# Splitting, squaring and keeping the first two chunks of x one by one, with new static orders, in a decoder layer on eight cores

### Which function is being tuned?

```python
hn = rms_norm(h, attn_norm_g[l])
proj = hn @ w_in[l]
q_a, k_a, v_a, c_q, c_kv, k_r, q_m = jnp.split(proj, IN_SPLITS, axis=-1)
...
y_a = swa_sink_attention(q_a, k_a, v_a, positions, swa_sinks[l])
...
y_b = mla_causal_attention(q_nope, q_rope, k_nope, k_rope, v_b)
...
kv_m = (rms_norm(mem, mem_norm_g[l]) @ w_mem_kv[l]).reshape(b, m_len, 2, MEM_HEADS, MEM_HEAD_DIM)
...
y_m = memory_cross_attention(q_m, k_m, v_m)
h = h + jnp.concatenate([y_a, y_b, y_m], axis=-1) @ w_out[l]
fn = rms_norm(h, ffn_norm_g[l])
h = h + (jax.nn.silu(fn @ w_gate[l]) * (fn @ w_up[l])) @ w_down[l]
```

### Which lines change?

The pair of stages x_sq.0 and x_hi.0, and x_lo.0, which handled the first two chunks together, becomes first_hi, first_sq and first_lo, one of each per chunk. The square of 1,024 columns becomes two of 512; the remainder of chunk 0 waits for the square and the copy of chunk 0 alone, by two new semaphores, and GpSimd's first copy becomes two. Around this ORDER is rewritten for all three engines and down to the last listed slots, and so is LOAD_ORDER. The work of TensorE and the bytes loaded are the same.

```diff
@@ -94,41 +94,41 @@
...
-    slot.xs.0 slot.xs.1 slot.xs.2 slot.xs.3 slot.qa.0 slot.xs.4 slot.xs.5 slot.qa.1 slot.qa.2 slot.qa.3
-    slot.qa.4 slot.xs.6 slot.qa.5 slot.qa.6 slot.qa.7 sum.x.0 slot.xs.7 fold.kr slot.cm.0 fold.qa slot.cm.1
-    slot.cm.2 slot.cm.3 turn_v.0 sum.ckv.0 slot.cm.4 slot.cm.5 sum.q_a.0 slot.cm.6 slot.cm.7 turn_c.0 sum.k_a.0
-    fold.cm turn_c.1 turn_c.2 turn_c.3 sum.k_r.0 scores.0 slot.uk.0 sum.c_q.0 sum.q_m.0 turn.0 swap.0 scores.1
-    values.0 sum.k_n0.1 slot.uq.0 slot.uq.1 fold.uq turn.1 values.1 sum.q_n.0 slot.o0.0 sum.q_r.0 slot.o0.1
...
+    slot.xs.0 slot.xs.1 slot.xs.2 slot.xs.3 slot.xs.4 slot.qa.0 slot.xs.5 slot.qa.1 slot.qa.2 slot.xs.6
+    slot.qa.3 slot.qa.4 slot.qa.5 slot.qa.6 slot.qa.7 sum.x.0 slot.xs.7 slot.cm.0 fold.kr slot.cm.1 turn_v.0
+    fold.qa slot.cm.2 slot.cm.3 sum.ckv.0 slot.cm.4 slot.cm.5 sum.q_a.0 slot.cm.6 slot.cm.7 sum.k_a.0 turn_c.0
+    fold.cm turn_c.1 turn_c.2 turn_c.3 scores.0 sum.k_r.0 slot.uk.0 sum.c_q.0 swap.0 sum.q_m.0 turn.0 scores.1
+    sum.k_n0.1 slot.uq.0 values.0 slot.uq.1 fold.uq turn.1 sum.q_n.0 values.1 slot.o1.0 sum.q_r.0 slot.o0.0
...
-    hi.xs.0.0 x_sq.0 x_hi.0 hi.xs.0.1 hi.xs.0.2 hi.xs.1.0 hi.xs.0.3 x_sq.1 x_hi.1 x_hi.2 hi.xs.1.1 x_sq.2
-    hi.xs.2.0 hi.xs.2.1 x_hi.3 x_sq.3 hi.xs.3.0 x_hi.4 hi.xs.3.1 x_sq.4 hi.xs.4.0 hi.xs.4.1 x_sq.5 hi.xs.5.0
...
-    lo.xs.0.0 x_lo.0 lo.xs.0.1 lo.xs.0.2 lo.xs.1.0 lo.xs.0.3 x_lo.1 lo.xs.1.1 x_add.1 x_lo.2 x_add.2 lo.xs.2.0
-    lo.xs.2.1 own.0 x_add.3 x_lo.3 lo.xs.3.0 own.1 lo.xs.3.1 x_lo.4 x_add.4 lo.xs.4.0 lo.xs.4.1 x_lo.5 lo.xs.5.0
...
+    first_hi.0 hi.xs.0.1 first_sq.0 first_hi.1 hi.xs.0.0 first_sq.1 hi.xs.0.3 hi.xs.0.2 x_sq.1 hi.xs.1.0 x_hi.1
+    x_sq.2 x_hi.2 hi.xs.1.1 hi.xs.2.0 x_hi.3 hi.xs.2.1 x_sq.3 hi.xs.3.0 x_hi.4 x_sq.4 hi.xs.3.1 hi.xs.4.0
...
+    first_lo.0 lo.xs.0.0 lo.xs.0.1 first_lo.1 lo.xs.0.2 lo.xs.0.3 lo.xs.1.0 x_lo.1 x_add.1 x_lo.2 lo.xs.1.1
+    own.0 x_add.2 lo.xs.2.0 lo.xs.2.1 lo.xs.3.0 x_lo.3 lo.xs.3.1 x_lo.4 lo.xs.4.0 x_add.3 lo.xs.4.1 x_lo.5
...
 
@@ -158,11 +158,11 @@
 PIECES = {0: 4, NS - 3: 4, NS - 2: 4, NS - 1: 6}
 
 LOAD_ORDER = """
-    gains first.0 piece.0 piece.1 first.1 piece.2 piece.3 xs.1 x.1 x.2 qa.0 xs.2 x.3 xs.6 xs.3 qa.2 x.4 xs.5
-    xs.4 qa.1 x.5 smalls qa.7 x.6 cm.1 qa.3 cm.6 qa.4 x.7 xs.7 cm.3 qa.6 qa.5 uk.0 cm.2 o1.0 cm.0 uq.1 cm.4
-    gu0.0 o1.2 cm.5 o0.7 cm.7 mem.0 uq.0 o0.6 o1.7 o0.5 o0.3 o1.3 o0.0 uv.0 o1.4 gu0.1 o1.1 causal mem.1 m.6
-    o0.2 o0.1 mem.2 gu0.2 m.1 mem.3 m.0 gu0.3 m.3 m.2 m.5 m.7 gu0.4 o0.4 gu0.5 gu0.6 mem.4 m.4 mem.5 gu0.7 gu1.0
-    gu1.1 mem.6 mem.7 o1.6 o1.5
+    gains first.0 piece.0 piece.1 first.1 piece.2 piece.3 x.1 xs.1 x.2 qa.0 xs.2 x.3 xs.3 xs.4 smalls x.4 xs.7
+    xs.5 qa.7 x.5 qa.2 xs.6 qa.3 qa.1 x.6 x.7 qa.6 qa.5 cm.6 qa.4 cm.2 cm.0 cm.3 cm.1 o1.0 uk.0 o1.2 cm.4 cm.5
+    cm.7 o1.1 gu0.0 uq.1 mem.2 uq.0 o0.2 m.7 mem.1 uv.0 o0.6 o0.5 o0.1 o1.3 o1.7 mem.3 gu0.1 mem.0 causal o0.0
+    m.1 o0.3 m.0 gu0.2 m.6 gu0.3 o0.7 gu0.4 m.2 o1.4 gu0.5 o0.4 m.3 mem.4 m.4 gu0.6 mem.5 gu0.7 mem.6 gu1.0 m.5
+    mem.7 o1.5 gu1.1 o1.6
 """
 
 
@@ -451,6 +451,7 @@
         mem_hi_done, mem_split, mem_squared, mem_summed = (sem("mem_hi_done"), sem("mem_split"), sem("mem_squared"),
                                                            sem("mem_summed"))
         kept, c_squared, c_summed = sem("kept"), sem("c_squared"), sem("c_summed")
+        first_kept, first_squared = sem("first_kept"), sem("first_squared")
         scores_done, max_ready, exp_done, p_ready, turned, pt_ready, values_done = (
             sem("scores_done"), sem("max_ready"), sem("exp_done"), sem("p_ready"), sem("turned"), sem("pt_ready"),
             sem("values_done"))
@@ -1062,27 +1063,25 @@
                         act.wait_ge(mem_summed, i - 1)
                     src = mem_raw[:, mem_at(2 * i):mem_at(2 * i) + 2].rearrange("p c q -> p (c q)")
                     A.activation((msq if i else msum)[:], src, ACT.Square).then_inc(mem_squared, 1)
+                elif stage == "first_hi":
+                    act.wait_ge(gain_in, 16)
+                    act.wait_ge(x_first[i], 16)
+                    A.activation(xg_hi[:, i], x_sb[:, i], ACT.Copy,
+                                 scale=gain[:, G_ATT + i:G_ATT + i + 1]).then_inc(xg_hi_done, 1)
+                elif stage == "first_sq":
+                    act.wait_ge(x_first[i], 16)
+                    A.activation(xsum[:, i * S:(i + 1) * S], x_sb[:, i], ACT.Square).then_inc(x_squared if i else first_squared, 1)
                 elif stage == "x_hi":
-                    if i == 0:
-                        act.wait_ge(gain_in, 16)
-                    else:
-                        act.wait_ge(x_in[i], 16)
+                    act.wait_ge(x_in[i], 16)
                     for c in (2 * i, 2 * i + 1):
-                        if i == 0:
-                            act.wait_ge(x_first[c], 16)
                         A.activation(xg_hi[:, x_at(c)], x_sb[:, x_at(c)], ACT.Copy,
                                      scale=gain[:, G_ATT + c:G_ATT + c + 1]).then_inc(xg_hi_done, 1)
                 elif stage == "x_sq":
-                    if i:
-                        act.wait_ge(x_in[i], 16)
-                    else:
-                        act.wait_ge(x_first[0], 16)
-                        act.wait_ge(x_first[1], 16)
+                    act.wait_ge(x_in[i], 16)
                     if i >= 3:
                         act.wait_ge(x_summed, i - 2)
-                    dst = xsq[:, i % 2] if i else xsum[:]
                     src = x_sb[:, x_at(2 * i):x_at(2 * i) + 2].rearrange("p c q -> p (c q)")
-                    A.activation(dst, src, ACT.Square).then_inc(x_squared, 1)
+                    A.activation(xsq[:, i % 2], src, ACT.Square).then_inc(x_squared, 1)
                 elif stage == "c_sq":
                     act.wait_ge(evac_done, EVAC_AT[f"ckv{i}"])
                     if i == 0:
@@ -1388,6 +1387,12 @@
                     if i > 1:
                         dve.wait_ge(c_summed, i - 1)
                     V.tensor_tensor(csum[:], csum[:], csq[:], ALU.add).then_inc(c_summed, 1)
+                elif stage == "first_lo":
+                    dve.wait_ge(x_squared if i else first_squared, 1)
+                    dve.wait_ge(kept if i else first_kept, 1)
+                    dve.wait_ge(xg_hi_done, i + 1)
+                    V.scalar_tensor_tensor(xg_lo[:, i], x_sb[:, i], gain[:, G_ATT + i:G_ATT + i + 1],
+                                           xg_hi[:, i].bitcast(F32), ALU.mult, ALU.subtract).then_inc(xg_done, 1)
                 elif stage == "x_lo":
                     dve.wait_ge(x_squared, i + 1)
                     dve.wait_ge(kept, i + 1)
@@ -1537,12 +1542,11 @@
             ins.then_inc(consts_made, 1)
 
 
-            for j in range(KC // 2):
-                if j:
-                    pool.wait_ge(x_in[j], 16)
-                else:
-                    pool.wait_ge(x_first[0], 16)
-                    pool.wait_ge(x_first[1], 16)
+            for c, done in enumerate((first_kept, kept)):
+                pool.wait_ge(x_first[c], 16)
+                G.tensor_copy(hT[:, c], x_sb[:, c, OWN]).then_inc(done, 1)
+            for j in range(1, KC // 2):
+                pool.wait_ge(x_in[j], 16)
                 G.tensor_copy(hT[:, 2 * j:2 * j + 2], x_sb[:, x_at(2 * j):x_at(2 * j) + 2, OWN]).then_inc(kept, 1)
     return nc
```

More of the change, by code:

```diff
@@ L102 @@
-    slot.o1.0 swap.1 sum.k_n1.1 scores.2 scores.3 slot.o0.2 slot.o1.1 slot.o0.3 slot.o1.2 turn.2 turn.3 mix.0
-    slot.o1.3 slot.uv.0 slot.m.0 slot.m.1 slot.m.2 slot.o1.4 slot.o0.4 slot.m.3 slot.m.4 slot.m.5 slot.m.6
-    slot.o0.5 sum.mem.0 slot.m.7 sum.k_m.0 sum.k_m.1 scores.4 slot.o1.5 scores.5 turn.4 turn.5 values.4 values.5
-    slot.o0.6 slot.o1.6 slot.o0.7 slot.o1.7 fold.o0 fold.o1 slot.gu0.0 slot.gu0.1 slot.gu0.2 sum.h.1
-    hi.xs.0.0 x_sq.0 x_hi.0 hi.xs.0.1 hi.xs.0.2 hi.xs.1.0 hi.xs.0.3 x_sq.1 x_hi.1 x_hi.2 hi.xs.1.1 x_sq.2
@@ L118 @@
-    copy_turned.5 y.2 lift.o0 lift.o1 sq.h.0 sq.h.1 rstd.h
-    lo.xs.0.0 x_lo.0 lo.xs.0.1 lo.xs.0.2 lo.xs.1.0 lo.xs.0.3 x_lo.1 lo.xs.1.1 x_add.1 x_lo.2 x_add.2 lo.xs.2.0
-    lo.xs.2.1 own.0 x_add.3 x_lo.3 lo.xs.3.0 own.1 lo.xs.3.1 x_lo.4 x_add.4 lo.xs.4.0 lo.xs.4.1 x_lo.5 lo.xs.5.0
-    x_add.5 lo.xs.5.1 x_lo.6 x_add.6 lo.xs.6.0 own.2 x_lo.7 lo.xs.6.1 setup.0 x_add.7 own.3 x_add.8 lo.xs.7.1
-    lo.xs.7.0 evac.ckv2 evac.ckv0 evac.ckv1 evac.va evac.ka angles.0 c_add.1 c_add.2 take.q_a evac.ckv3 c_add.3
@@ L124 @@
[L124 to L128, removed]
@@ L129 @@
-    lo.m.4.1 m_add.6 mem_lo.10 lo.m.5.0 m_add.7 mem_lo.11 lo.m.5.1 mem_lo.12 lo.m.6.0 mem_lo.13 lo.m.6.1
-    lo.m.7.0 m_add.8 mem_lo.14 mem_lo.15 lo.m.7.1 evac.mk1 evac.mk2 evac.mk3 evac.mk0 evac.mv0 evac.mv1 soft.4
-    soft.5 p_norm.4 p_norm.5 h.0 h.1 h.2 h.3 tree.h.0
+    slot.xs.0 slot.xs.1 slot.xs.2 slot.xs.3 slot.xs.4 slot.qa.0 slot.xs.5 slot.qa.1 slot.qa.2 slot.xs.6
```

(32 more changed lines are left out.)

### Where does the old version spend its time?

How to read it: one execution, slowest core, us unless ns; L and a number is a source line. 1 busy time by engine, 2 the same in 40 slices (tenths; PEclk the granted TensorE clock), 3 DMA queues, 4 the chain that set the end, 5 groups by cost and what they waited for, 6 DMA issues and landing times.

```text
span 623.4 us, 7189 instructions; the slowest of 8 cores (617.8 to 623.4 us)
## 1 busy us (share of the span) xinstructions
PE 497.7 (80%) x2480; PEld 253.1 (41%) x2480; DVE 142.7 (23%) x269; ACT 124.1 (20%) x214; POOL 7.8 (1%) x28
## 2 busy tenths in 40 slices
PE   2999989897999999899999766666576756567657
PEld 1877554363258786433333222121121211135334
DVE  2564425664253564130000000000000000000000
ACT  3544225643344453120010000000000000000000
POOL 2100000000000000000000000000000000000000
PEclk9999999998899999699999999999989999998999
DMA  7799999999899865899999999999999999999997
GB/s 222 224 320 325 345 338 327 339 339 333 306 297 314 308 258 214 293 320 344 345 343 345 327 335 342 340 342 348 316 336 342 337 346 343 320 343 343 326 348 225
DMA packets 32577, 198.81 MB, mean 319 GB/s; under 512 B 4256, under 2 KB 5408, under 8 KB 10656
## 3 DMA queue, kind: packets, MB, share of 16 engines
q1 hardware_dynamic: 32400, 198.24, 94.3%
q10 hardware_dynamic: 144, 0.13, 0.1%
HBM read 197.83 MB, written 0.52 MB: 318 GB/s over the span
## 4 chain that ended last, share of the span: by engine, by line
PE 37%; SPq 35%; DMA 20%; issue 3%; ACT 2%; DVE 2%; ACTq 0%; DVEq 0%
SPq L578 33%; PE bank L781 16%; DMA raw<-w_down 9%; DMA raw<-w_own 8%; PE bank L653 3%; PE bank L654 3%; PE bank L655 3%; SPq L581 2%; DMA x_sb<-xT 2%; PE bank L692 1%; PE bank L693 1%; PE bank L694 1%; PE bank L891 1%; DMA raw<-w_x 1%; PE bank L805 1%
## 5 line engine op out<-in xcount | busy, mean ns | idle before, releaser
L781 PE MATMUL bank<-raw,hg 128*64 128x512 f32 x704 | 163.6, 602 | 46.4 <-DMA raw<-w_gate_up 43.5
L781 PEld LDWEIGHTS bank<-raw,hg 128*64 128x64 f32 x704 | 50.3, 137 | 151.4 <-issue 151.3
L805 PE MATMUL bank<-raw,hid 128*64 128x256 f32 x352 | 46.1, 395 | 21.2 <-DMA raw<-w_down 20.9
L781 PE MATMUL bank<-raw,hid 128*64 128x512 f32 x176 | 42.8, 601 | 25.0 <-DMA raw<-w_down 25.0
L1363 DVE TENSOR_TENSOR w_lo<-raw,w_hi 128x1024 fp32r<-128x1024 f32 (+3 forms) x36 | 37.6, 1046 | 51.4 <-ACT w_hi L1049 51.2
L1160 ACT ACTIVATE lifted<-bank 128x512 f32<-128x512 f32 (+1 forms) x17 | 10.0, 590 | 183.9 <-PE bank L781 182.5
L653 PE MATMUL bank<-xg_hi,w_hi 128*128 128x512 f32 (+1 forms) x96 | 35.1, 366 | 13.9 <-DVE xg_lo L1396 12.0
L805 PEld LDWEIGHTS bank<-raw,hid 128*64 128x64 f32 x352 | 29.4, 140 | 38.0 <-issue 31.9
L1049 ACT ACTIVATE w_hi<-raw 128x1024 fp32r<-128x1024 f32 (+3 forms) x36 | 33.4, 936 | 55.4 <-PE bank L721 25.4
L654 PE MATMUL bank<-xg_lo,w_hi 128*128 128x512 f32 (+1 forms) x96 | 34.6, 360 | 0.0
L655 PE MATMUL bank<-xg_hi,w_lo 128*128 128x512 f32 (+1 forms) x96 | 34.6, 360 | 0.0
(11 more groups left out here) (223 smaller groups left out, 489.7 us busy)
## 6 DMA issues: line engine op xcount, KB each, us to landing
raw<-w_gate_up SPq DMA_DIRECT2D x88, 1024.0 KB, 32.5
raw<-w_down SPq DMA_DIRECT2D x41, 1024.0 KB, 33.7
raw<-w_own SPq DMA_DIRECT2D x16, 1024.0 KB, 18.1
raw<-w_out SPq DMA_DIRECT2D x16, 1024.0 KB, 20.2
raw<-w_mem SPq DMA_DIRECT2D x8, 1024.0 KB, 10.4
raw<-w_x SPq DMA_DIRECT2D x7, 832.0 KB, 11.5
x_sb<-xT SPq DMA_DIRECT2D x7, 512.0 KB, 9.7
raw<-w_down SPq DMA_DIRECT2D x10, 256.0 KB, 22.1
```

Source lines behind the costliest of these rows:

```text
L781: last = mm(bank[BANK[name]][half * T:(half + 1) * T, 0:width], x[:, c], w[:, o:o + width], start=c == 2 * parts[0], stop=c == 2 * parts[- ...
L805: last = mm(bank[b][half * T:(half + 1) * T, LEFT], hid[:, c], w[:, o:o + BLK // 2], start=c == 0, stop=c == FB * BC - 1)
```

### How fast was the old version?

| | before |
|---|---|
| median of 2 runs | 626.48 us (625.12 to 627.83) |
| the profiled execution's own time | 625.13 us |
| its span on the slowest core | 623.4 us (cores: 617.8 to 623.4) |
| PE, PEld, DVE, ACT busy | 80%, 41%, 23%, 20% |
| DMA of the main queue | 198.24 MB, 94.3% of 16 engines' span |
| mean rate | 319 GB/s |

### What happened to the run time?

The edit saved 1.2% of the run time.

The kernel after takes 618.86 us (median of 11 runs, 617.43 to 621.47) where the kernel before, run on the same chips, takes 627.62 us. The ratio is 0.9879, with a 95% interval from 0.9853 to 0.9905: 1.2% faster, some 7.6 us, where 1.2 us were forecast. The profiled execution took 619.85 us, and its cores span 609.4 to 618.1 us.

A forecast was written before the change was run, and what follows sets the result against it. The prediction took the weight stream as the limit in the last half and TensorE ahead of it: 626.5 us less 0.6 for the split and about 0.6 for the orders gives 625.3 us, range 620.5 to 629.5.

The forecast's parts named there:

- TensorE as the limit ahead of about 300 us, the stream of loads behind: Whole kernel: weight stream limits the last half; ahead of that TensorE holds the stream back, DMA share 0.81 from 200 to 230 us.
- one for one: To the kernel's end: a TensorE head start passes only through loads issued earlier, each microsecond at most once.
- 0.6 us from the split: Kernel head: per-chunk square, rounded part and remainder let the first matmul start at about 11.4 us, from 11.97; 0.6 us gained.
- The gap of the stream near 22 us moving up by as much: From 22 to 24 us, DMA share 0.00, fourth x pair awaiting the first xs slot: gap moves up 0.6 us, costing that much less.
- About 0.6 us for the rewritten orders: Own-token weights, a 3.6 us TensorE wait: coming behind xs slots more often may save or cost 1 to 2 us; about 0.6 gained.
- The way to the other side, a load order that puts a slot that TensorE wants soon behind others: Rewritten load list: a soon-wanted slot comes late or the queue head waits for a place; some 4 us lost, ending near 630.

### Why the prediction had the direction and missed the size

The main cause of the measured 1.2% is this. The new orders ahead of about 115 us bring TensorE to the end of the own-token slots (qa and cm, the input projection of the core's own tokens) 5.8 us earlier (111.7 us in place of 117.6, mean of the cores). The new orders behind that let it keep this lead, above all because the output weights that it wants near 155 us stand earlier in a stream of loads that has no slack. Both are needed. The new front orders with the old back made the kernel slower (ratio 1.0049, 1.0029 to 1.0069); the new back orders with the old front gave only 0.9948 (0.9929 to 0.9968). With nothing more than the loads of output slots 0.1 and 0.2 exchanged with those of 0.7 and 0.6, the new front with the old back took 0.9897 of the time of before (0.9864 to 0.993). And with only the load of output slot 0.1 moved back in the kernel after, so that it ends after 50.0 MB of the stream and not after 41.9, the ratio was 1.0002 (0.9986 to 1.0019).

The forecast was 1.2 us, 0.6 from the split and 0.6 from the rewritten orders, and some 7.6 us were measured. The direction came out as forecast, but in part by luck: the term that made the gain, the rewritten orders, was said to "save or cost 1 to 2 us" and was given its sign without a reason.

- **TensorE as the limit ahead of about 300 us, the stream of loads behind: right from 160 us on, wrong ahead of it.** From 200 to 230 us TensorE was busy without a gap on every core of both kernels, and from 400 to 500 us the DMA share is 1.00 in both. The lead passed to the end almost one for one, as was argued: 7.7 us at the start of the memory stage, 7.5 us at the first load of w_down, 6.6 us of span and 7.6 us of time. But from 30 to 160 us the stream too was busy for nearly all of its time before (0.99 from 30 to 120 us and 0.98 from 120 to 160, means of the cores). There TensorE's lead bought no bytes: at 120 us both kernels had moved 37.0 MB. The stream took nearly all of its own lead, 2.6 MB, between 160 and 260 us (80.9 MB in place of 78.4 moved by 260 us).

- **0.6 us from the split: the right kind, too large, and too small for the times.** From the landing of the second chunk of x to the first matmul it takes 2.86 us on every core of the four kernels with the stages in pairs, and 2.48 to 2.55 us (means of the cores) in the seven traces with the split: 0.3 to 0.4 us. The forecast let ScalarE begin with the second chunk as it landed; on core 1 after, it landed at 8.18 us and ScalarE, still at work for the first chunk, began its rounded part at 8.59. With the split alone the ratio was 0.9988 (0.9955 to 1.0022), which agrees with 0.6 us as well as with none, and without it but with all new orders 0.9875 (0.9835 to 0.9915), the same as with it. The starts of single cores mislead here: core 1 moved from 11.97 to 10.76 us between the two traces, mostly because it was among the four late cores in the first and among the four early ones in the second.

- **The gap of the stream near 22 us moving up by as much: nothing to show for it.** It is gone on core 1 (share 0.00 before and 1.01 after, from 22 to 24 us), but that core went from the late group to the early one; the mean share from 0 to 30 us is 0.76 in both kernels, and by 30 us they had moved 7.17 and 7.21 MB.

- **About 0.6 us for the rewritten orders: the step that failed.** The prediction took one wait, 3.6 us for own-token weights, allowed 1 to 2 us of it to be saved or lost and set 0.6 us as the net. It gave no reason why most of the wait should stay, and none of it stayed: from the first matmul to the last own-token slot TensorE stood idle for 5.2 us before and 0.7 us after (means of the cores), and of these 4.4 us the wait for own-token weights is 3.0, a wait for a copy by ScalarE 0.8 and the waits for VectorE's remainders of weights 0.5. With the time at half clock (1.5 us before, 0.4 after) that makes some 4.9 us, and the stretch is 5.6 us shorter. Then 1.9 us more come by the memory stage (5.8 to 7.7 us); the granted clock from 120 to 160 us, 0.91 before and 0.96 after on the mean, is worth about as much, an estimate of 0.05 times 40 us. Which moves in the lists, of loads or of stages, took the waits away was not tested.

- **The way to the other side, a load order that puts a slot that TensorE wants soon behind others: the right mechanism, on the wrong kernel.** It was named as a risk of the new list, at some 4 us. It was the old list that had it: the load of output slot 0.1 ended after 49.5 MB, was issued at 147.8 us and landed at 160.4 (means of the cores), just in time because TensorE was late: it waited at most 1.2 us for it. With TensorE 5 us ahead it became a wait of 6.1 us on the mean. The price was about double what was forecast: moving that one load back in the kernel after cost 7.8 us at the start of the memory stage. Of these 6.1 us are waiting (7.6 us of waits for w_out on the mean of the cores, 1.6 us without the move). The granted clock was lower too, 0.93 from 160 to 200 us on the mean where it had been 1.00; that this is the rest is likely and was not shown apart.

Of the loads, the Trainium skill, DMA: Bandwidth & Descriptors, section Queues, rings and completion order, says that on each DMA engine descriptors are consumed in ring order. By that, an earlier issue into a full queue gains nothing; the traces agree: with the new front and the old back the load of output slot 0.1 was issued 4.4 us earlier than before and landed at 161.2 us in place of 160.4 (means of the cores). Over three kernels that load landed at 114.9, 137.6 and 160.4 us with 34.3, 41.9 and 49.5 MB loaded up to and with it, 334 GB/s in between.

Of the clock, the Trainium skill, TensorE: Matmul & The Clock Gate, section Part 1: The HAM clock gate, says that the default state is throttled and that activity releases it. The trace agrees: on core 2 of the kernel with the new front and the old back the granted clock fell in a wait of 5.91 us, was 0.50, 1.2 GHz, from 160 to 165 us, and was 1.00 again behind 166 us, with matmuls running.

What stays open: which of the new list's other moves matter, and whether the new engine orders behind the own-token slots are worth anything of their own. With all loads new and those orders old, the memory stage started at 188.4 us, 4 us later than in the kernel after, but the times of that run had no interval.

### What carries over to other kernels?

Where a stream of loads and an engine both run near their limit in the same stretch, read for each load how many bytes stand ahead of it and when the engine will ask for it, and do so for the engine's position after the change, not before it: a load that lands just in time shows little or no wait and still stops every gain ahead of it. Test the two halves of a large reorder apart and together; here they gave +0.5%, -0.5% and -1.2%. And start the estimate of what a reorder may give from all of the engine's idle time in the stretch (window less busy time) and its time at half clock, here 5.2 us and 1.5 us for a gain of 5.6, and give a reason for each part of it that is to stay.

### What did the runs show of the hardware?

Four of the eight cores start their first work later than the other four, in every one of the eleven traces, and which four changes from trace to trace: the first matmul starts at 10.8 to 11.4 us on one half and at 12.0 to 12.8 on the other in the kernel before, 10.7 to 11.0 and 12.2 to 12.6 after, and the means of the halves are 1.2 to 1.7 us apart. Already the second chunk of x lands that much later (9.6 in place of 8.2 us before). Of each pair of neighbouring cores (0 and 1, 2 and 3, 4 and 5, 6 and 7) one was early and one late in all eleven traces. A comparison of the first 20 us between two traces has to be made over all cores.

With the stream's share at 0.98 to 1.00, a load's landing followed the bytes ahead of it and not its issue: 49.5 MB up to and with it meant a landing at 160.4 and at 161.2 us, with issues at 147.8 and 143.3.

The longer waits for data were followed by a lower clock. With one load moved back the cores waited 6.6 to 9.4 us, and the granted clock from 160 to 200 us was 0.88 to 0.98; with waits of 0.7 to 2.7 us at the same place it was 1.00 on all cores. The 6.1 us of added waiting came with 7.8 us of delay.
